# The first norm of a hybrid decoder layer with x brought in as columns: ones matmuls in six token blocks in place of transposes on the chip

## The diff under test

The host lays x out a second time, as `xT`: for each of six blocks of tokens (main 414, 320, 336; the others 352, 344, 344) the 2048 channels lie as 16 rows of columns per partition. A block comes in four chunks of four such rows, through eight buffers. ScalarE squares a chunk into bf16, TensorE sums it over the partitions with a matrix of 1/128, ScalarE takes -1/2 as a power by Ln and Exp, and VectorE multiplies chunk, weight and root into `xT3` or `xTp3`. There are no transposes of x, no scaled copies and no `pow`. The first two units of a block take their 16 matmuls in four steps, as the chunks come. Slabs 1 to 3 are issued at other points.

```diff
+        xslot = [45936 + i * 1656 for i in range(4)] + [20376, 21784, 27592, 29640]
+        xsq_ = [T(a, 828).bitcast(BF) for a in (43452, 44280, 45108, 39204)]
+        xr_ = [T(38052, 414), T(38466, 414)]
...
+        xblocks = [(xT3, 0, 414), (xT3, 414, 320), (xT3, 734, 336)] + [(xTp3, c0, n) for c0, n in pblocks]
+        XSLOT = [0, 1, 2, 3, 4, 5, 6, 7, 0, 1, 2, 3] + [4, 5, 0, 1, 2, 3] * 2
+        XSQ = [c % 4 for c in range(12)] + [c % 3 for c in range(12, 24)]
...
+        XO_AT = {0: 0, 9: 3, 16: 4, 22: 5}
+        XO_IN = {0: 1, 2: 2}
+        XS_AT = {0: (("sq", 0), ("sq", 1), ("sq", 2), ("sq", 3), ("rt", 0), ("sq", 4), ("sq", 5), ("sq", 6), ("sq", 7),
+                     ("rt", 1)),
+                 2: (("sq", 8), ("sq", 9), ("sq", 10), ("sq", 11), ("rt", 2)),
+                 6: (("sq", 12), ("sq", 13)), 8: (("sq", 14), ("sq", 15)), 10: (("rt", 3),),
+                 11: (("sq", 16), ("sq", 17)), 15: (("sq", 18), ("sq", 19)), 16: (("rt", 4),),
+                 18: (("sq", 20), ("sq", 21)), 21: (("sq", 22), ("sq", 23)), 22: (("rt", 5),)}
+        XN_AT = {0: tuple(range(12)), 10: (12,), 12: (13,), 13: (14,), 14: (15,), 17: (16,), 19: (17,), 20: (18,),
+                 22: (19,), 23: (20,), 24: (21,), 25: (22,), 26: (23,)}
...
-            def x_tile(i):
-                n = xtiles[i][1]
-                xb = xnb[i % 2]
-                e.wait_ge(v_c.s, v_c.at("identb"))
-                if i % 2 == 0:
-                    e.wait_ge(v_x.s, v_x.at("xn", i))
-                else:
-                    e.wait_ge(a_x.s, a_x.at("xn", i))
-                for hf in range(2):
-                    p3 = psb(4 + hf).rearrange("p (k t) -> p k t", t=128)
-                    if i:
-                        e.wait_ge(v_x.s, v_x.at("xT", i - 1, hf))
-                    for k in range(8):
-                        ins = e.transpose(out=p3[:, k, 0:n], in_=xb[0:n, (hf * 8 + k) * 128:(hf * 8 + k + 1) * 128],
-                                          identity=identb[0:n, 0:n])
-                    ins.then_inc(p_x.on(i, hf), 1)
+            def x_ones(b):
+                n = xblocks[b][2]
+                if b >= 2:
+                    e.wait_ge(a_x.s, a_x.at("ln", b - 2))
+                for c in range(4 * b, 4 * b + 4):
+                    e.wait_ge(a_x.s, a_x.at("sq", c))
+                    for k in range(4):
+                        ins = e.matmul(ps(4 + b % 2)[:, 0:n], onesb, xsq_[XSQ[c]][:, k * n:(k + 1) * n],
+                                       start=(c % 4 == 0 and k == 0), stop=(c % 4 == 3 and k == 3))
+                    ins.then_inc(p_x.on(c), 1)
...
+            def first_unit(u, b, m, bi):
+                c0, n, _ = MB[bi]
+                for c in range(4 * bi, 4 * bi + 4):
+                    if c % 4 == 3 and u in XO_IN:
+                        x_ones(XO_IN[u])
+                    e.wait_ge(v_x.s, v_x.at(c))
+                    for k in range(c % 4 * 4, c % 4 * 4 + 4):
+                        ins = e.matmul(ps(b)[:, 0:n], wb[0][:, k, m * 128:(m + 1) * 128], xT3[:, k, c0:c0 + n],
+                                       start=(k == 0), stop=(k == 15))
+                return ins
+            e.wait_ge(v_c.s, v_c.at("identb"))
             for gp in range(4):
                 for u, (kind, m, bi) in enumerate(UN[gp]):
                     un = gp * NU + u
                     b = un % 3
-                    for i in (X_AT.get(u, ()) if gp == 0 else ()):
-                        x_tile(i)
...
+                        x_ones(XO_AT[u])
...
+                        e.wait_ge(v_x.s, v_x.at(4 * bi if kind == "of" else 23 if kind[0] == "p" else 11))
...
-            def x_sq(i):
-                n = xtiles[i][1]
-                b = xbuf(i)[0]
-                e.wait_ge(d_x[b].s, d_x[b].at(i))
-                if i:
-                    e.wait_ge(a_x.s, a_x.at("sq", i - 1))
-                e.activation(out=xsq[0:n, :], in_=xin[b][0:n, :], func=AF.Square, scale=D ** -0.5,
-                             accum_out=ssb[0:n, i:i + 1]).then_inc(a_x.on("sq", i), 1)
-            def x_sc(i):
-                n = xtiles[i][1]
-                e.wait_ge(g_x.s, g_x.at("rs", i))
-                if i >= 2:
-                    e.wait_ge(p_x.s, p_x.at(i - 2, 1))
-                e.activation(out=xnb[1][0:n, :], in_=xin[xbuf(i)[0]][0:n, :], func=AF.Copy,
-                             scale=ssb[0:n, 32 + i:33 + i]).then_inc(a_x.on("xn", i), 1)
+            def x_sq(c):
+                n, o = xblocks[c // 4][2], user_of(XSQ, c)
+                e.wait_ge(d_x[XSLOT[c]].s, d_x[XSLOT[c]].at(c))
+                if o is not None:
+                    e.wait_ge(p_x.s, p_x.at(o))
+                e.activation(out=xsq_[XSQ[c]][:, 0:4 * n], in_=T(xslot[XSLOT[c]], 4 * n), func=AF.Square,
+                             scale=0.25).then_inc(a_x.on("sq", c), 1)
+            def x_root(b):
+                n = xblocks[b][2]
+                r = xr_[b % 2][:, 0:n]
+                e.wait_ge(p_x.s, p_x.at(4 * b + 3))
+                if b >= 2:
+                    e.wait_ge(v_x.s, v_x.at(4 * b - 5))
+                e.activation(out=r, in_=ps(4 + b % 2)[:, 0:n], func=AF.Ln, bias=EPS).then_inc(a_x.on("ln", b), 1)
+                e.wait_ge(a_x.s, a_x.at("ln", b))
+                e.activation(out=r, in_=r, func=AF.Exp, scale=-0.5).then_inc(a_x.on("rt", b), 1)
...
-            def x_scale(i):
-                if i < 18:
-                    n = xtiles[i][1]
-                    e.wait_ge(g_x.s, g_x.at("rs", i))
-                    if i >= 2:
-                        e.wait_ge(p_x.s, p_x.at(i - 2, 1))
-                    e.tensor_scalar(out=xnb[0][0:n, :], in0=xin[xbuf(i)[0]][0:n, :], scalar1=ssb[0:n, 32 + i:33 + i],
-                                    scalar2=None, op0=ALU.mult).then_inc(v_x.on("xn", i), 1)
-            def x_tile(i):
-                n = xtiles[i][1]
-                dst3, t0 = xdst(i)
-                if i == 1:
-                    x_scale(2)
-                for hf in range(2):
-                    p3 = psb(4 + hf).rearrange("p (k t) -> p k t", t=128)
-                    e.wait_ge(p_x.s, p_x.at(i, hf))
-                    e.tensor_tensor(out=dst3[:, hf * 8:hf * 8 + 8, t0:t0 + n], in0=p3[:, :, 0:n],
-                                    in1=vcol(V_GMIX + hf * 8, 8).unsqueeze(2).to_broadcast([128, 8, n]),
-                                    op=ALU.mult).then_inc(v_x.on("xT", i, hf), 1)
-                if i in (4, 6):
-                    x_scale(i + 2)
-                elif i % 2 and i not in (1, 5, 7):
-                    x_scale(i + 1)
+            def x_chunk(c):
+                dst3, c0, n = xblocks[c // 4]
+                e.wait_ge(a_x.s, a_x.at("rt", c // 4))
+                for k in range(4):
+                    kk = c % 4 * 4 + k
+                    ins = e.scalar_tensor_tensor(out=dst3[:, kk, c0:c0 + n], in0=xchunk(c)[:, k, :],
+                                                 scalar=vcol(V_GMIX + kk), in1=xr_[c // 4 % 2][:, 0:n], op0=ALU.mult,
+                                                 op1=ALU.mult)
+                ins.then_inc(v_x.on(c), 1)
...
             slab(0, 0)
-            e.wait_ge(v_c.s, v_c.at("zero"))
-            for i in range(18):
-                if i == 5:
-                    slab(0, 1)
-                if i == 8:
-                    slab(0, 2)
-                if i == 10:
-                    slab(0, 3)
-                x_rs(i)
+            e.wait_ge(a_x.s, a_x.at("sq", 5))
+            slab(0, 1)
+            e.wait_ge(v_x.s, v_x.at(6))
+            slab(0, 2)
+            e.wait_ge(v_x.s, v_x.at(7))
+            slab(0, 3)
...
-            for i, (r0, n) in enumerate(xtiles):
-                b, j = xbuf(i)
-                if i == 4:
-                    e.wait_ge(a_x.s, a_x.at("sq", 3))
-                if j is not None:
-                    if j % 2 == 0:
-                        e.wait_ge(v_x.s, v_x.at("xn", j))
-                    else:
-                        e.wait_ge(a_x.s, a_x.at("xn", j))
-                e.dma_start(out=xin[b][0:n, :], in_=xall[r0:r0 + n, :]).then_inc(d_x[b].on(i, by=16), 16)
-                if i == 5:
+            x0 = 0
+            for c in range(24):
+                n, o = xblocks[c // 4][2], user_of(XSLOT, c)
+                if c == 4:
+                    e.wait_ge(a_x.s, a_x.at("sq", 2))
+                if o is not None:
+                    e.wait_ge(v_x.s, v_x.at(o))
+                e.dma_start(out=T(xslot[XSLOT[c]], 4 * n), in_=xT_d[:, x0:x0 + 4 * n]).then_inc(
+                    d_x[XSLOT[c]].on(c, by=16), 16)
+                x0 += 4 * n
+                if c == 7:
...
+        blocks = [(1040, 414), (1454, 320), (1774, 336), (0, 352), (352, 344), (696, 344)]
+        xT = np.ascontiguousarray(np.concatenate(
+            [xall[r:r + n].T.reshape(16, 128, n).transpose(1, 0, 2).reshape(128, 16 * n) for r, n in blocks], axis=1))
```

(87 more changed lines are left out.)

## The computation

```python
z = rmsnorm(h, g_mix) @ w_in          # 2048 -> 6144 columns: q, f, i, out gate | GLU value, GLU gate
o_a = gated_linear_recurrence(q, f, i) ; o_b = conformer_conv(ga, gb)
h = h + concat(o_a, o_b) @ w_out
h = h + (silu(rmsnorm(h, g_ffn) @ w_gate) * (rmsnorm(h, g_ffn) @ w_up)) @ w_down
def rmsnorm(x, g): return x * rsqrt(mean(x * x, axis=-1) + EPS) * g
```

## The kernel as it stood

| | |
|---|---|
| Time, median of 3 (lowest, highest) | 1790.7 us (1786.55, 1790.76) |
| The profiled execution's time / span of its slowest core | 1786.13 us / 1784.5 us |
| PE (TensorE matmuls) busy | 1683.4 us, 94% |
| DVE (VectorE) / ACT (ScalarE) / POOL (GpSimd) busy | 485.8 / 481.2 / 196.8 us |
| Granted TensorE clock, mean of the eight cores' values | 0.980 to 0.986 |
| PE busy in the first two of 40 slices (44.6 us each) | 3 and 6 tenths |
| DMA busy in the first two slices | 9 and 6 tenths |
| In the chain of waits: last transfer of main x ends / units 4 and 5 end | 55.87 us / 71.66 us |

### Profiler output for the unedited kernel

How to read it: one execution, slowest core, us unless ns; L and a number is a source line. 1 busy time by engine, 2 the same in 40 slices (tenths; PEclk the granted TensorE clock), 3 DMA queues, 4 the chain that set the end, 5 groups by cost and what they waited for, 6 DMA issues and landing times.

```text
span 1784.5 us, 33883 instructions; the slowest of 8 cores (1775.9 to 1784.5 us)
## 1 busy us (share of the span) xinstructions
PE 1683.4 (94%) x13840; PEld 1192.6 (67%) x13840; DVE 485.8 (27%) x921; ACT 481.2 (27%) x895; POOL 196.8 (11%) x167
## 2 busy tenths in 40 slices
PE   3689999999998998999999999999999999999997
PEld 2457767667665564455666666666666679999986
DVE  3453454535544223343111111111111100000016
ACT  4552354544554545111101010101000001100103
POOL 2121011110131100000100101011010000000016
PEclk9789999999999999999999999999999999999999
DMA  9677254362588995634647466665865595555556
GB/s 237 125 180 99 45 95 75 72 101 45 95 171 151 165 174 104 197 131 72 89 54 95 58 85 77 82 88 71 111 81 78 72 224 72 66 66 66 71 85 192
DMA packets 257828, 188.25 MB, mean 105 GB/s; under 512 B 5243, under 2 KB 248443, under 8 KB 253359
## 3 DMA queue, kind: packets, MB, share of 16 engines
q0 software_dynamic: 193840, 102.77, 44.9%
q1 hardware_dynamic: 63837, 83.32, 15.7%
HBM read 254.20 MB, written 27.91 MB: 158 GB/s over the span
## 4 chain that ended last, share of the span: by engine, by line
PE 85%; ACT 4%; DVE 4%; DMA 3%; issue 3%; SPq 0%; DVEq 0%; ACTq 0%; POOL 0%; POOLq 0%
PE PS L471 51%; PE PS L778 16%; PE PS L705 6%; PE PS L494 5%; DMA arena<-xall 3%; PE PS L555 2%; PE PS L760 1%; DVE arena L1228 1%; ACT L837 1%; ACT arena L807 1%; ACT arena L798 0%; DVE arena L1242 0%; PE PS L358 0%; PE PS L677 0%; PE PS L721 0%
## 5 line engine op out<-in xcount | busy, mean ns | idle before, releaser
L471 PE MATMUL PS<-arena 128*128 128x344 bf16 (+6 forms) x6528 | 987.3, 312 | 8.3 <-DVE arena L1107 8.3
L471 PEld LDWEIGHTS PS<-arena 128*128 128x128 bf16 x6528 | 635.3, 98 | 337.8 <-issue 13.6
L778 PE MATMUL PS<-arena 128*128 128x256 bf16 x2816 | 310.2, 273 | 0.8 <-DVE arena L1495 0.8
L778 PEld LDWEIGHTS PS<-arena 128*128 128x128 bf16 x2816 | 275.6, 98 | 33.5 <-issue 1.2
L1495 DVE TENSOR_TENSOR arena<-PS,arena 128x352 bf16<-128x352 f32 (+1 forms) x132 | 68.5, 519 | 546.7 <-PE PS L471 546.7
L1036 ACT ACTIVATE arena<-PS 128x352 f32<-128x352 f32 (+1 forms) x132 | 60.8, 460 | 556.5 <-PE PS L471 556.5
L494 PE MATMUL PS<-arena 128*128 128x256 bf16 (+1 forms) x1152 | 141.7, 280 | 1.5 <-ACT arena L899 1.4
L494 PEld LDWEIGHTS PS<-arena 128*128 128x128 bf16 (+1 forms) x1152 | 110.7, 99 | 20.5 <-issue 2.1
L1668 POOL DMA_DIRECT2D arena<-w_gate x22 | 25.3, 1148 | 700.6 <-PE PS L471 516.5
L1058 ACT ACTIVATE arena<-arena 128x256 bf16<-128x256 f32 x64 | 26.6, 416 | 272.2 <-DVE arena L1534 272.2
L705 PE MATMUL PS<-arena 128*128 128x512 bf16 x448 | 99.9, 384 | 0.0
(11 more groups left out here) (192 smaller groups left out, 1049.7 us busy)
## 6 DMA issues: line engine op xcount, KB each, us to landing
arena<-w_in POOLq DMA_DIRECT2D x24, 1024.0 KB, 11.9
arena<-xall SPq DMA_DIRECT2D x24, 1024.0 KB, 9.5
arena<-w_gate POOLq DMA_DIRECT2D x22, 1024.0 KB, 10.1
arena<-w_up POOLq DMA_DIRECT2D x22, 1024.0 KB, 14.2
arena<-w_down POOLq DMA_DIRECT2D x7, 2816.0 KB, 22.2
arena<-arena SPq DMA_DIRECT2D x128, 65.8 KB, 3.6
arena<-sh SPq DMA_DIRECT2D x16, 512.0 KB, 5.0
shn<-arena SPq DMA_DIRECT2D x16, 512.0 KB, 5.9
```

The costliest lines, as they stand in the source:

```text
L471: ins = e.matmul(ps(b)[:, 0:n], w[:, k, m * 128:(m + 1) * 128], src3[:, k, c0:c0 + n], start=(k == 0), stop=(k == 15))
L778: ins = e.matmul(ps(j % 7)[:, 0:256], hm_[k][:, ti * 128:ti * 128 + 128], w[:, k, :], start=(k == 0), stop=(k == NFF - 1))
```

## Timing with the edit

The kernel now needs 0.54% less time.

| | before | after |
|---|---|---|
| Time, median of 4 (lowest, highest) | 1789.31 us (1786.55, 1790.76) | 1778.66 us (1776.68, 1780.66) |
| Profiled execution: time / span of its slowest core | 1786.13 / 1784.5 us | 1779.19 / 1777.7 us |
| PE, DVE, ACT, POOL busy | 1683.4, 485.8, 481.2, 196.8 us | 1675.3, 483.9, 477.3, 177.6 us |

After to before the ratio is 0.9946, with an interval of 0.9927 to 0.9965: 10.7 us less. On the chip of experiments 1 to 4 cores 0 to 3 ran at a lower granted clock, whatever the kernel, so there cores 4 to 7 are compared, by the median, over the executions in which these four kept their clock, of the median of their spans.

The account below looks back on a forecast made before the run. TensorE carries the kernel, but the change acts in the first 139 us, where it waits for data. Net 3 + 11.4 + 2.3 - 8, or 9 us, mostly kept: 1782 us, range 1771 to 1791.

Parts of the forecast that it names:

- a slab moves out of the way of the main x: Before unit 6, two rather than three weight slabs must be in with main x; about 3 us earlier.
- the first units end at 68 to 69 us: Units 4 and 5, ending at 71.66 us before, end at 68 to 69, after the last main chunk lands near 53.
- three sums of 2.4 us in place of nine groups of transposes: Between the first units and 138.69 us, nine transpose groups of 1.05 us or more become three sums; 2.3 us gained.
- the wait for scaled copies goes, and 3 to 5 us come back at each of two places: Up to 138.69 us, 11.4 us of TensorE waits go; 3 to 5 return at block four and at chunk 23.
- the strongest way to slower: The longer chain stalls TensorE at blocks three, four and six over 20 us, clock lowered: 1798 us; slower 0.10.
- most is kept: Behind the first stage TensorE is nearly full, so most of the 9 us gained there is kept.

Follow-up runs that it names:

- experiments 1 to 4: Kernel before without squares and power, 1765.0 us, or with slab 2 later, 1780.8; changed kernel with whole units, 1784.1, or slab 0 first, 1774.5 (cores 4 to 7).

## Review

### Why the prediction was right in its time and wrong in its steps

**The time.** 1782 us was forecast, in a range of 1771 to 1791, faster with 0.68. Measured: 1778.66 us against 1789.31, ratio 0.9946 (0.9927 to 0.9965). The gain forecast at the end of the first stage was 9 us; 11.2 were there at unit 33, and the parts were not the ones forecast: 3 us before unit 6 and 6 behind it were counted, 7.7 and 3.5 measured (unit 6 is the first on the second weight slab, unit 33 ends the stage read here). That the sum came out so near is in part luck: a term of 3 us was worth nothing, the first units ended 5 to 6 us sooner than forecast along another path, and the stage behind them gave 2 us less than counted.

**The main cause is the interleaving of the first units with x.** TensorE begins unit 0 at the same time in both kernels (31.6 and 31.7 us) and reaches unit 6 after 31.1 us and not 39.2. In columns, x can be multiplied a quarter of the channels at a time, so the changed kernel's units start on a quarter of a block, and the next block's sum of squares is placed inside the unit ahead. With both undone and everything else of the change kept, unit 0 to unit 6 took 40.6 us, unit 6 came at 76.0 us in place of 63.0, and the kernel was 6.6 us slower than before (1784.1 against 1777.5 us, cores 4 to 7 of one chip). Of the 13 us at unit 6 9.5 are this distance, and the rest goes with a later unit 0 (35.8 us), which on five of the eight cores now waited for the last multiply of its block. With the four steps kept and only the sums moved between the units, it took 35.5 us, and the kernel's time did not differ from before (ratio 1.0006, interval 0.9977 to 1.0034), though at unit 33 it was still 6.3 us ahead. So columns and sums in place of transposes bring nothing before unit 6 by themselves.

**Step: a slab moves out of the way of the main x, 3 us.** This failed. The forecast counted bytes: two slabs in place of three ahead of the last main tile. But of the three slabs of the kernel before, 3.15 MB, only 2.0 to 2.5 MB had moved when its last main tile landed at 56 us. With slab 2 issued behind the last main tile in the kernel before, and nothing else changed, unit 6 stayed where it was (70.3 against 70.7 us). The bytes were not what the last units waited for; the chain of square, power, scaled copy, transpose and multiply was: without squares and power the kernel before came to unit 6 3.9 us earlier, and would have come 6.3 earlier had it not then waited for slab 1.

**Step: the first units end at 68 to 69 us.** 63.0 measured, and it was the path that failed. The forecast set the landing of the last main chunk of x at 53 us and added square, sum, root, sixteen multiplies and a second unit behind it. On core 2, where unit 5 ended last of all cores (66.4 us), that chunk landed at 47.3 us, 5.7 sooner, and the end came 19.1 us later where 15 to 16 were counted. Its square did not start until 49.6 us, because ScalarE squared the third block's four chunks in one go from 45.89 us, behind its work for unit 1; none of them waited for a load. What led to unit 6, by the profile's chain of all eight cores, was a path from the landing of the first weight slab: three steps of unit 0 (35.23 to 39.23 us on core 2), the second block's sum, root and multiplies, the third block's sum and root, its sixteen multiplies (54.68 to 62.45, 7.76 us where 8 were counted), and the last steps of units 4 and 5. On seven of the eight cores unit 6 came 30.8 to 31.9 us behind unit 0, on the eighth 32.3, though unit 0 itself began at anything from 29.8 to 35.2 us.

**Step: three sums of 2.4 us in place of nine groups of transposes, a gain of 2.** This failed. Between units 6 and 33 the three sums took 10.0 us, 3.3 each, and the transposes 10.4 (medians of the cores, added from the timelines' rows). Four matmuls on a chunk took 0.74 to 0.76 us at full clock (granted clock 1.00 on core 2 at 73 to 75 us), and up to 1.30 at the lower one (core 2 at 119.63 us, behind a wait of 3.01; granted clock 0.57 and then 0.50 in the two us there).

**Step: the wait for scaled copies goes, and 3 to 5 us come back at each of two places.** The balance was about right, the places were not. The kernel before was idle 12.2 us between units 6 and 33, the changed one 8.7: the 3.5 us won there are this difference. It waits at blocks four, five and six (4.9, 2.1 and 3.0 us on core 2), each time for ScalarE's squares. The stall of over 20 us that was held to be the strongest way to slower did not come. With squares, sums and roots left out 62.0 us remain without a pause, which is 80.8 less 8.7 of waits less 10.0 of sums, to 0.1 us. In the kernel before, leaving out squares and power saved 13.1 us of this stage. In ScalarE's program the squares stood in front of the scaled copies, and the change took away only the copies.

**Not seen: slab 0.** The forecast had no wait for weights. In the changed kernel unit 0 waited 7.0 to 11.4 us, and slab 0 ended the wait, 2.1 to 6.5 us after the first chunk of x had been multiplied; everything up to unit 6 then hung on it. In the kernel before the slab had landed at 26.5 us (core 5), before TensorE had x for unit 0. The slab's queue and x's had packets in flight together, and the slab comes in smaller ones (0.93 MB in 1815 packets against 3.70 MB in 876, core 2, to 23 us): of its 1.05 MB 0.93 had moved by 23 us, while it landed at 34.84. The Trainium skill, DMA: Bandwidth & Descriptors, "Queues, rings and completion order", says that each engine goes round the queues it has work for, a packet at a time; the trace agrees in so far as unit 0 started later the fewer pauses x's queue had: at 31.7 us in the changed kernel and at 40.7 with its loads never held by squares and roots. Yet this wait is no free gain: with slab 0 let ahead, unit 0 started 3.6 us earlier and unit 6 3.6 us later, as then the loads of x led the chain. The second block's sum put in front of unit 0, where it would not wait for the slab, was not tried; its squares were done at 37.4 us on core 2, and the sum started at 39.0.

**Step: most is kept.** It held in the main. Of 11.2 us at unit 33 10.4 were left at the start of the output projection and 8 at its end, by the two profiled executions; the medians of the times differ by 10.7. From its first to its last matmul the output projection took 110.0 us before and 112.1 after (medians of the cores). It stayed near 110 in the runs that started from the kernel before and near 112 in those that started from the changed one, so the loss comes with the change; by what stays open.

### What to carry to other kernels

When a matmul waits for a producer that works in parts, order the work so that the consumer starts on the first part and the next part's producer stands inside the consumer, not behind it: here that was worth 13 us at the seventh unit, 9.5 of them on the way from the first, and the change of layout alone nothing. Before adding terms behind the last load, ask whether that load heads the chain at all: here the first weight slab did. A load stage at full use is a trade: holding x back for the weights made the first unit 3.6 us earlier and the last 3.6 us later. Count a replacement at the size at which its pieces run, between waits: sums of four matmuls cost what the transposes had cost.

### What the runs showed of the hardware

- A load of 1 MB of weights on GpSimd's queue, issued at 1.6 us beside x's loads on SyncE's queue, held unit 0 back until 29.8 to 35.2 us on the eight cores of the changed kernel, and until 37.3 to 43.5 us where x's loads waited for no square, sum or root. In the kernel before it had landed at 26.5 us on core 5.
- VectorE's multiply of two float32 operands and a column in SBUF took 9.05 us for sixteen of 414 columns and 7.49 for sixteen of 320, 566 and 468 ns from one to the next, a little over 1 ns per column (98 / 94). The mean duration of one, which overlaps with its neighbours, is 641 and 547 ns by the profile. The Trainium skill, VectorE: DVE Perf Modes, "The TRN2 errata — SBUF-src ops pay a fixed extra latency per instruction", gives (N+151)/0.96 ns for a float32 add; by it 588 and 491 ns would be estimates, 4 to 5% above what these multiplies took from one to the next.
- Groups of four matmuls of 336 columns took 0.73 us at 57.04 us and 1.28 us at 58.75 and 60.66 us, on core 2 of the changed kernel. The granted clock there was 1.00 from 55 to 57 us, 0.50 from 58 to 64 and 1.00 again from 65 us on, the two levels of 2.4 and 1.2 GHz. Before it fell, between 57 and 58 us, TensorE had been idle for 2.20 us and had taken one group; it rose in the course of units 4 and 5, which ran without a pause from 62.58 us.
